# A mixer layer on eight cores: another order of VectorE's last steps, each block's end cut in two, and ScalarE's inverse root

## The chip, the cores and the metric

The kernel runs on the 8 cores of one Trainium2 chip. Each core computes 512 of the 4,096 tokens by itself (and projects the 128 tokens before them once more, as keys and values for its first block); the cores exchange nothing. The metric is device time in microseconds (us) of the slowest core, as the median of the runs shown.

## The reference, cut to what matters

One layer: an RMS norm, one input projection of 1024 to 2,816 columns, two branches (a spatial gate over chunks of 128 tokens, and attention over a window of 128 keys), then one output projection, a second RMS norm and the residual:

```
h = rms_norm(x, pre_g)
proj = h @ w_in
y_a = chunked_spatial_gating(u, vv, ln_g, ln_b, w_s, b_s) * silu(a_z)
y_b = sliding_window_sink_attention(q, k, v, sinks, rel_bias) * silu(b_z)
y = concatenate([y_a, y_b], axis=-1) @ w_out
return x + y * rsqrt(mean(y * y) + NORM_EPS) * post_g
```

The change is in how the last line is computed, and in the work on VectorE and ScalarE that stands just ahead of it.

## The kernel before, in words

All matrix products run on TensorE in float32r. Each operand is split into a high part (a copy by ScalarE, `copy`, L907) and a low part (a subtraction by VectorE), and a product is three matmuls: high by high, high by low, low by high. The order of the work is written out by hand, one list of steps for each engine, and the engines meet only at semaphores. An engine works its list in order: a step that waits holds up all behind it.

**The output projection** (`project_y`, `multiply`, L841) is the last part of TensorE's list. The 512 tokens are four blocks t = 0 to 3 of 128 tokens, taken as pairs p = 0 (blocks 0, 1) and p = 1 (blocks 2, 3). The product of a pair is made of seven products of half size, with sums and differences of the factors ahead of them and sums behind them. `PRODUCTS` is their order, as (product, pair), 12 matmuls of 128x512 each, and its end is

```
PRODUCTS = [..., (6, 0), (6, 1), (5, 0), (5, 1), (2, 0), (4, 0), (4, 1), (3, 0), (2, 1), (3, 1)]
```

Each product waits for the low part of its factor (`factor_lo`, L1522) and, in the first pair, of its weights (`split_w` of VectorE, L1492). A product that builds on a copied sum waits for ScalarE's copy of it: product 5 for `copy_p1_6(p)`, product 4 for `copy_p7(p)`. The weights of products 2, 4 and 3 are split last; those of 2 and 3 come by a DMA of SyncE's queue that is issued once product (1, 1), or (7, 1), is done, and those of 4 are a sum that VectorE makes (`sum_w`, L1482).

**The pieces of y.** Each block's 1024 columns are two pieces of 512. `PIECES` lists the eight in the order in which they are done: 0 is block 1's second half (product (5, 0)), 1 is block 3's second half ((5, 1)), 2 is block 0's first ((2, 0)), 3 block 1's first ((4, 0)), 4 block 3's first ((4, 1)), 5 block 0's second ((3, 0)), 6 block 2's first ((2, 1)), 7 block 2's second ((3, 1)). So the blocks are complete in the order 1, 3, 0, 2 (`FINISHED`). What is done with a piece o:

- `sum_y(o)` (VectorE, L1535): pieces 0, 1, 3 and 4 are still to be added to a copied sum, from PSUM into `y_gained`.
- `square_y(o)` (ScalarE, L1086): the sum of squares of the piece, a Square with an accumulator, which a second instruction reads out into `mean_sq_y`. Behind a block's last piece follows the root (L1091), with the block's other sum (`part_sq_y`) as its bias.
- `sum_squares(o)` (VectorE, L1552): adds the first piece's sum and the epsilon into `part_sq_y`.
- `gain_y(o)` (VectorE, L1545): the piece times `post_gain`, which was halved beforehand.

**A block's end**, `finish(t)` on VectorE: `sum_sq_y` is the whole mean square (L1566); `gain_y` of the block's last piece; the reciprocal of ScalarE's root (L1570); one Newton step, with r for that reciprocal and s for the mean square, as (r*r*s - 3) * r in two instructions (L1572, L1574), whose factor of -1/2 is in `post_gain`; then the residual, in pieces (L1580): `residual(t) = y_gained * rstd_y + residual(t)`. Blocks 1, 3 and 0 have two such pieces of 512 columns, block 2 has one of 512 and two of 256. `link` stands for an instruction that counts up a semaphore on which VectorE then waits, before it reads that result.

**The stores.** Each piece of the residual is stored by SyncE (L509) once it is written, the last but one of block 2 by ScalarE's queue (L1212). A block's residual is in `xs` (blocks 0 and 1) or in a part of `wo_raw` (blocks 2 and 3).

**Names in the rows.** `wide`, `proj_a`, `proj_b` and `pv` are PSUM banks; `p` is a copied sum (`p7`, `p1_6`); `small` holds `sum_sq_y`, `rstd_y` and `newton_y`. `wo_hi`, `wo_step_hi` and `wo` are split weights, `factors` and `factors_last` split factors. `load_root_table` is a small activation behind `square_y(0)` that has ScalarE's table for the root loaded early.

Of the kernel before, what the change touches and what calls it, by code (L numbers as in the profile page):

```python
# [11 lines left out]
ACTF = mybir.ActivationFunctionType  # L12
# [16 lines left out]
def build(nc, x_t, x_rows, halo_mask, pre_g, w_in, ln_g, ln_b, w_spatial, b_spatial, sinks, rel_bias, w_out,  # L29
# [22 lines left out]
    with ctx:  # L52
# [41 lines left out]
        root_y = sb(ctx, "root_y", [P, OWN])  # L94
# [810 lines left out]
        def _(act):  # L905
# [166 lines left out]
            def copy_p1_6(p):  # L1072
                act.wait_ge(multiplied, nth(6, p) + 1)
                copy(p1_6[:, p, :], sum_banks[p]).then_inc(p1_6_copied, 1)

            def square_y(o):
                t, a, e, product = PIECES[o]
                if o in DIRECT:
                    act.wait_ge(multiplied, nth(*product) + 1)
                    source = (first_banks if product[0] == 2 else sum_banks)[t // 2]  # L1080
                else:
                    act.wait_ge(y_summed, SUMMED.index(o) + 1)
                    source = y_gained[:, t, a:e]
                if o:
                    act.wait_ge(y_squared, o)
                act.activation(squares_out[:, 0:e - a], source, ACTF.Square, scale=float(D) ** -0.5,  # L1086
                               accum_out=mean_sq_y[:, o:o + 1]).then_inc(y_squared, 1)
                if o == LAST_PIECE[t]:
                    act.wait_ge(y_squared, o + 1)
                    act.wait_ge(part_sq_set, PART_ORDER.index(t) + 1)  # L1090
                    act.activation(root_y[:, t:t + 1], mean_sq_y[:, o:o + 1], ACTF.Sqrt,  # L1091
                                   bias=part_sq_y[:, t:t + 1]).then_inc(root_set, 1)

            def split_ws():
# [73 lines left out]
            def load_root_table():  # L1168

                act.wait_ge(y_squared, 1)  # L1170
                act.activation(small[:, 3:4], mean_sq_y[:, 0:1], ACTF.Sqrt)

            split_w(1)
            gate_silu()
# [25 lines left out]
            copy_p7(1)  # L1200
            split_w(2)
            copy_p1_6(0)
            copy_p1_6(1)
            split_w(4)
            split_w(3)
            square_y(0)
            load_root_table()
# [7 lines left out]
        def _(dve):  # L1215
            steps = 0

            def link(ins):

                nonlocal steps  # L1220
                steps += 1
                ins.then_inc(dve_steps, 1)
                dve.wait_ge(dve_steps, steps)
# [332 lines left out]
                else:  # L1556
                    link(ins)

            def finish(t):

                f = FINISHED.index(t)
                pieces = [(a, e) for u, a, e in OUT_CHUNKS if u == t]
                last = LAST_PIECE[t]
                dve.wait_ge(y_squared, last + 1)
                dve.wait_ge(part_sq_set, PART_ORDER.index(t) + 1)
# [1 line left out]
                                  ALU.add).then_inc(sum_sq_set, 1)  # L1567
                gain_y(last)
                dve.wait_ge(root_set, f + 1)
                link(dve.reciprocal(root_y[:, t:t + 1], root_y[:, t:t + 1]))  # L1570
                dve.wait_ge(sum_sq_set, f + 1)
                link(dve.scalar_tensor_tensor(out=newton_y, in0=root_y[:, t:t + 1], scalar=root_y[:, t:t + 1],  # L1572
                                              in1=sum_sq_y, op0=ALU.mult, op1=ALU.mult))
                dve.scalar_tensor_tensor(out=rstd_y, in0=newton_y, scalar=-3.0, in1=root_y[:, t:t + 1], op0=ALU.add,  # L1574
                                         op1=ALU.mult).then_inc(rstd_y_set, 1)
                dve.wait_ge(rstd_y_set, f + 1)
                dve.wait_ge(*((late_in, 16) if t == 2 else (xs_in[t % 2], 16 * (t // 2 + 1))))
                dve.wait_ge(y_gained_set, last + 1)
# [123 lines left out]
            split_w(4, 1)  # L1702
            factor_lo(4, 1)
            sum_y(0)
            sum_y(1)
            split_w(3, 0)
            split_w(3, 1)
            factor_lo(3, 0)
            factor_lo(3, 1)
            factor_lo(2, 1)  # L1710
            sum_squares(0)
            gain_y(0)
            sum_squares(1)
# [1 line left out]
            sum_y(3)  # L1715
            sum_squares(2)
            gain_y(2)
            sum_y(4)
            finish(1)
            finish(3)  # L1720
            finish(0)
            sum_squares(6)
            gain_y(6)
            finish(2)


# [39 lines left out]
```

## Time and profile before

| | us |
|---|---|
| runs | 203.36, 203.45, 223.8 |
| median of the runs | 203.45 |
| the profiled execution, device time | 203.62 |
| its span, slowest core (core 5) | 201.3 |
| spans of the other cores | 200.0 to 201.2 |
| TensorE busy in the span | 193.1 |
| VectorE busy | 166.0 |
| ScalarE busy | 128.8 |

The span runs from the first to the last instruction of a core; what lies around it, 2.3 us, is start and end of the launch. The profile is one execution, seen on its slowest core. In its rows PE is TensorE, DVE VectorE, ACT ScalarE, POOL GpSimd, SP SyncE; a "q" behind the name is the engine's queue. L1566 is a line of the kernel before; in the changed kernel lines from 1558 on are numbered otherwise.

### The profile page before, as it was taken

Reading aid. Unit: us, or ns where it says so; the run is one execution under the profiler, and the core shown is the slowest. Engines: PE = TensorE matmul, PEld = TensorE weight load, DVE = VectorE, ACT = ScalarE, POOL = GpSimd, SP = SyncE. Lnnn points to the kernel's source line nnn. Section 1 sums busy time; section 2 is a strip of 40 time slices with the busy share of each in tenths; the row PEclk is TensorE's granted clock in tenths of the full one; section 3 lists DMA queues with packets and bytes.
Section 4 is the critical chain, followed back from the end, with each engine's and each line's share of the span. In section 5 each row is a group of like instructions: output and inputs, shape, how many; then the busy total and the mean of one; then the engine's idle time right before and its main releaser. Section 6 shows DMA issues by size and latency. Waiting matters only on the chain.

```text
span 201.3 us, 2731 instructions; the slowest of 8 cores (200.0 to 201.3 us)
## 1 busy us (share of the span) xinstructions
PE 193.1 (96%) x962; PEld 161.1 (80%) x962; DVE 166.0 (83%) x276; ACT 128.8 (64%) x235; POOL 50.2 (25%) x47
## 2 busy tenths in 40 slices
PE   7999999999999999999999999999999999999950
PEld 6788888888888888887888788878888888888840
DVE  0639959889987998798489988996999699598993
ACT  3459563828999739971999293496648756782330
POOL 1003000003930670060117982847300000000000
PEclk9999999999999999999999999999999999999995
DMA  4889799299976689999780300999500656720264
GB/s 124 220 261 324 208 311 357 73 279 301 140 117 198 148 240 103 103 105 110 176 258 16 104 0 9 238 302 298 199 0 12 199 149 184 202 90 0 79 219 124
DMA packets 18061, 33.12 MB, mean 165 GB/s; under 512 B 1456, under 2 KB 4592, under 8 KB 18048
## 3 DMA queue, kind: packets, MB, share of 16 engines
q1 hardware_dynamic: 16416, 29.80, 52.2%
q0 software_dynamic: 1344, 2.70, 11.4%
q10 hardware_dynamic: 288, 0.46, 0.6%
q8 instruction: 8, 0.13, 0.3%
q14 instruction: 5, 0.04, 0.1%
HBM read 30.33 MB, written 6.82 MB: 185 GB/s over the span
## 4 chain that ended last, share of the span: by engine, by line
PE 92%; DVE 4%; issue 2%; DVEq 0%; POOL 0%; POOLq 0%
PE proj_a L633 22%; PE proj_b L633 22%; PE wide L841 14%; PE wide L697 6%; PE wide L761 4%; PE pv L799 4%; PE pv L700 3%; PE proj_b L641 2%; PE proj_a L697 2%; PE wide L700 2%; PE wide L677 2%; PE wide L627 2%; PE pv L633 1%; PE pv L627 1%; PE proj_b L841 1%
## 5 line engine op out<-in xcount | busy, mean ns | idle before, releaser
L633 PE MATMUL proj_b<-ring,xt 128*128 128x512 f32 x144 | 35.5, 393 | 0.0
L633 PE MATMUL proj_a<-ring,xt 128*128 128x512 f32 x144 | 34.9, 392 | 0.0
L633 PEld LDWEIGHTS proj_a<-ring,xt 128*128 128x128 f32 x144 | 26.7, 188 | 5.4
L633 PEld LDWEIGHTS proj_b<-ring,xt 128*128 128x128 f32 x144 | 26.5, 188 | 5.3
L548 POOL TENSOR_SCALAR_AFFINE_SELECT probs_t<-probs_t 128x512 fp32r<-128x512 f32 x16 | 15.6, 993 | 36.6 <-ACT probs_t L907 33.2
L1301 DVE TENSOR_TENSOR ring<-ring_raw,ring 128x1024 fp32r<-128x1024 f32 x16 | 20.1, 1276 | 1.1 <-ACT ring L907 1.0
L907 ACT ACTIVATE ring<-ring_raw 128x1024 fp32r<-128x1024 f32 x16 | 16.1, 1048 | 0.1
L697 PE MATMUL wide<-xt,wq 128*128 128x512 f32 x54 | 15.3, 392 | 0.0
L633 PE MATMUL proj_a<-xt,ring 128*128 128x512 f32 x48 | 12.7, 396 | 0.0
L999 ACT ACTIVATE probs<-probs,row 128x128 f32<-128x128 f32 x32 | 12.4, 387 | 0.0
L841 PE MATMUL wide<-wo,factor 128*128 128x512 f32 x40 | 11.9, 391 | 0.0
L633 PE MATMUL proj_b<-xt,ring 128*128 128x512 f32 x48 | 11.8, 394 | 0.0
L700 PE MATMUL pv<-wq,xt 128*128 128x256 f32 x54 | 11.5, 281 | 0.0
L697 PEld LDWEIGHTS wide<-xt,wq 128*128 128x128 f32 x54 | 10.2, 189 | 1.6
L907 ACT ACTIVATE xt<-xt_raw,gain 128x640 fp32r<-128x640 f32 (+1 forms) x8 | 6.5, 814 | 6.7 <-DMA xt_raw<-in_x_turned 6.7
L633 PEld LDWEIGHTS proj_b<-xt,ring 128*128 128x128 f32 x48 | 8.9, 188 | 1.8
L907 ACT ACTIVATE wq<-wq_raw 128x768 fp32r<-128x768 f32 (+1 forms) x11 | 7.1, 652 | 4.8 <-DMA wq_raw<-in_w_in 4.5
L1274 DVE TENSOR_TENSOR wq<-wq_raw,wq 128x768 fp32r<-128x768 f32 x6 | 5.7, 951 | 5.4 <-ACT wq L907 5.3
L700 PE MATMUL wide<-wq,xt 128*128 128x256 f32 x36 | 10.1, 280 | 0.0
L841 PE MATMUL wide<-wo,factors 128*128 128x512 f32 x40 | 10.0, 389 | 0.0
L633 PEld LDWEIGHTS proj_a<-xt,ring 128*128 128x128 f32 x48 | 8.5, 188 | 1.4
L700 PEld LDWEIGHTS pv<-wq,xt 128*128 128x128 f32 x54 | 8.9, 188 | 0.8
(210 smaller groups left out, 450.5 us busy)
## 6 DMA issues: line engine op xcount, KB each, us to landing
ring_raw<-in_w_in SPq DMA_DIRECT2D x16, 512.0 KB, 7.0
wo_raw<-in_w_out SPq DMA_DIRECT2D x5, 1024.0 KB, 6.9
wq_raw<-in_w_in SPq DMA_DIRECT2D x6, 384.0 KB, 9.4
xt_raw<-in_x_turned SPq DMA_DIRECT2D x7, 320.0 KB, 8.3
w_sum<-in_w_out SPq DMA_DIRECT2D x2, 1024.0 KB, 18.1
w_sum<-in_w_out POOLq DMA_DIRECT2D x2, 1024.0 KB, 23.5
wo_raw<-w_sum SPq DMA_DIRECT2D x2, 1024.0 KB, 10.8
xs<-in_x_rows SPq DMA_DIRECT2D x2, 512.0 KB, 11.2
```

What stands on the lines that cost most here:

```text
L548: pool.affine_select(out=probs_t[:, 1, part, heads, :], in_=probs_t[:, 0, part, heads, :].bitcast(F32), compare_op=ALU.is_ge, fill=0.0, ba ...
L627: return pe.transpose(target, source, ident[:, :])
L633: ins = pe.matmul(target, stationary(part), moving(w), start=(first and part == 0 and w == 0), stop=(last and part == 1))
L697: pe.matmul(q_banks[j], wq[:, wq_place(k), w, j * P:(j + 1) * P], xt[:, part, k, P:TOKENS], start=False, stop=stop)
L700: last = pe.matmul(kv_banks[slot], xt[:, part, k, token_slice(slot)], wq[:, wq_place(k), w, BW:QKV], start=False, stop=stop and slot >= 2)
L761: last = pe.matmul(wide[:, h // 2, (h % 2) * 2 * P:(h % 2 + 1) * 2 * P], q_stack[:, h, :], moving, start=(part == 0), stop=(part == 1))
L799: last = pe.matmul(pv[0:(2 - part) * HD, g, :], values, probs_t[:, s, part, GH * g:GH * g + GH, :].rearrange("p h q -> p (h q)"), start=(j ...
L841: ins = pe.matmul(target, factor(j, p, part)[:, k, :], (w_hi, w_lo)[w][j][:, k, columns], start=first and k == part == w == 0, stop=k == K ...
L907: return act.activation(target, source, ACTF.Copy, scale=scale)
L999: last = act.activation(probs[:, h, :], probs[:, h, :], ACTF.Exp, bias=neg_max[:, h:h + 1], accum_out=row_sum[:, h:h + 1])
L1274: dve.tensor_tensor(wq[:, wq_place(k), 1, :], wq_raw[:, wq_place(k), 1, :], wq[:, wq_place(k), 0, :].bitcast(F32), ALU.subtract).then_inc( ...
L1301: dve.tensor_tensor(ring_part(ring, g, i, 1), ring_part(ring_raw, g, i, 1), ring_part(ring, g, i, 0).bitcast(F32), ALU.subtract).then_inc( ...
```

## The change

It has four parts.

1. ScalarE computes 1/sqrt(|x|) where it computed sqrt(x) (L1091, and in `load_root_table`), and VectorE's reciprocal is gone.
2. `finish(t)` is two functions. `invert_root(t)` has all up to `rstd_y`, `finish(t)` the residual. `sum_y(4)` stands between the two of block 1; those of the other blocks follow one another.
3. On VectorE the three `factor_lo` steps of (3, 0), (3, 1) and (2, 1) stand ahead of `sum_y(1)` and `split_w(3, ...)`, not behind them.
4. On ScalarE `split_w(4)` stands ahead of `copy_p1_6(1)`.

```diff
@@ square_y
-                    act.activation(root_y[:, t:t + 1], mean_sq_y[:, o:o + 1], ACTF.Sqrt,
+                    act.activation(root_y[:, t:t + 1], mean_sq_y[:, o:o + 1], ACTF.Abs_reciprocal_sqrt,
                                    bias=part_sq_y[:, t:t + 1]).then_inc(root_set, 1)
@@ load_root_table
-                act.activation(small[:, 3:4], mean_sq_y[:, 0:1], ACTF.Sqrt)
+                act.activation(small[:, 3:4], mean_sq_y[:, 0:1], ACTF.Abs_reciprocal_sqrt)
@@ ScalarE's list
             copy_p1_6(0)
+            split_w(4)
             copy_p1_6(1)
-            split_w(4)
             split_w(3)
@@ VectorE
-            def finish(t):
-
+            def invert_root(t):
                 f = FINISHED.index(t)
-                pieces = [(a, e) for u, a, e in OUT_CHUNKS if u == t]
                 last = LAST_PIECE[t]
                 dve.wait_ge(y_squared, last + 1)
                 dve.wait_ge(part_sq_set, PART_ORDER.index(t) + 1)
...
                 gain_y(last)
                 dve.wait_ge(root_set, f + 1)
-                link(dve.reciprocal(root_y[:, t:t + 1], root_y[:, t:t + 1]))
                 dve.wait_ge(sum_sq_set, f + 1)
...
+
+            def finish(t):
+                f = FINISHED.index(t)
+                pieces = [(a, e) for u, a, e in OUT_CHUNKS if u == t]
+                last = LAST_PIECE[t]
                 dve.wait_ge(rstd_y_set, f + 1)
@@ VectorE's list
             sum_y(0)
+            factor_lo(3, 0)
+            factor_lo(3, 1)
+            factor_lo(2, 1)
             sum_y(1)
             split_w(3, 0)
             split_w(3, 1)
-            factor_lo(3, 0)
-            factor_lo(3, 1)
-            factor_lo(2, 1)
...
+            invert_root(1)
             sum_y(4)
             finish(1)
+            invert_root(3)
             finish(3)
+            invert_root(0)
             finish(0)
             sum_squares(6)
             gain_y(6)
+            invert_root(2)
             finish(2)
```

The instructions of VectorE where part 3 moves them; the two rows with `p` are `sum_y(0)` and `sum_y(1)`, the row with `wo_step_hi` is `split_w(3, ...)`, the rows of L1522 are the three `factor_lo`:

```order
 L1522 TENSOR_TENSOR factors_last<-pv,factors_last 128x512 [waits factor_hi_set]
-L1535 TENSOR_TENSOR y_gained<-wide,p 128x512 [waits p7_copied,multiplied] x2
-L1492 TENSOR_TENSOR wo<-wo_raw,wo_step_hi 128x1024 [waits wo_hi_set] x2
+L1535 TENSOR_TENSOR y_gained<-wide,p 128x512 [waits p7_copied,multiplied]
 L1522 TENSOR_TENSOR factors<-factors_raw,factors 128x512 [waits factor_hi_set]
 L1522 TENSOR_TENSOR factors_last<-factors_raw_last,factors_last 128x512 [waits factor_hi_set]
 L1522 TENSOR_TENSOR factors_last<-pv,factors_last 128x512 [waits factor_hi_set]
+L1535 TENSOR_TENSOR y_gained<-wide,p 128x512 [waits p7_copied,multiplied]
+L1492 TENSOR_TENSOR wo<-wo_raw,wo_step_hi 128x1024 [waits wo_hi_set] x2
 L1552 TENSOR_SCALAR part_sq_y<-mean_sq_y 128x1 [waits y_squared]
```

Three rows of L1522 have moved from behind four other instructions into the place between the two sums; nothing was added.

The end of VectorE's list, block 2, in the kernel before; from the row of L1566 on it is `finish(2)`:

```order
L1552 TENSOR_SCALAR part_sq_y<-mean_sq_y 128x1 [waits y_squared]
L1545 TENSOR_TENSOR y_gained<-proj_a,post_gain 128x512 [waits y_squared]
L1566 TENSOR_SCALAR small<-mean_sq_y,part_sq_y 128x1 [waits part_sq_set,y_squared]
L1545 TENSOR_TENSOR y_gained<-wide,post_gain 128x512 [waits y_squared]
L1570 RECIPROCAL root_y<-root_y 128x1 [waits root_set]
L1572 SCALAR_TENSOR_TENSOR small<-root_y,small 128x1 [waits sum_sq_set,dve_steps]
L1574 SCALAR_TENSOR_TENSOR small<-small,root_y 128x1 [waits dve_steps]
L1580 SCALAR_TENSOR_TENSOR wo_raw<-y_gained,small,wo_raw 128x512 [waits y_gained_set,late_in,rstd_y_set]
L1580 SCALAR_TENSOR_TENSOR wo_raw<-y_gained,small,wo_raw 128x256 x2
```

And in the changed kernel:

```order
L1552 TENSOR_SCALAR part_sq_y<-mean_sq_y 128x1 [waits y_squared]
L1545 TENSOR_TENSOR y_gained<-proj_a,post_gain 128x512 [waits y_squared]
L1564 TENSOR_SCALAR small<-mean_sq_y,part_sq_y 128x1 [waits part_sq_set,y_squared]
L1545 TENSOR_TENSOR y_gained<-wide,post_gain 128x512 [waits y_squared]
L1569 SCALAR_TENSOR_TENSOR small<-root_y,small 128x1 [waits sum_sq_set,root_set]
L1571 SCALAR_TENSOR_TENSOR small<-small,root_y 128x1 [waits dve_steps]
L1582 SCALAR_TENSOR_TENSOR wo_raw<-y_gained,small,wo_raw 128x512 [waits y_gained_set,late_in,rstd_y_set]
L1582 SCALAR_TENSOR_TENSOR wo_raw<-y_gained,small,wo_raw 128x256 x2
```

The row of the reciprocal is gone, and its wait for ScalarE's root is now one of the first Newton instruction.

ScalarE, where part 4 moves `split_w(4)` (the two rows `wo<-wo_raw`) into the place between `copy_p1_6(0)` and `copy_p1_6(1)` (the rows `p_6<-wide`):

```order
 L907 ACTIVATE wo_hi<-wo_raw 128x1024 [waits multiplied,ring_in1_2]
 L907 ACTIVATE wo_hi<-wo_raw 128x1024
-L907 ACTIVATE p_6<-wide 128x512 [waits multiplied] x2
+L907 ACTIVATE p_6<-wide 128x512 [waits multiplied]
 L907 ACTIVATE wo<-wo_raw 128x1024 [waits wo_summed,wo_lo_set]
 L907 ACTIVATE wo<-wo_raw 128x1024 [waits wo_summed]
+L907 ACTIVATE p_6<-wide 128x512 [waits multiplied]
 L907 ACTIVATE wo_step_hi<-wo_raw 128x1024 [waits multiplied,ring_in1_3]
 L907 ACTIVATE wo_step_hi<-wo_raw 128x1024
```

The second copy now stands behind two weight copies; the lists of TensorE and SyncE have the same instructions in the same order as before, and so has ScalarE's from `split_w(3)` on, its table loads included.

## Rows read from the trace of the kernel before

**Rows 1.** The page, part 1 (busy us, share of span, instructions).
```profile
PE 193.1 (96%) x962; PEld 161.1 (80%) x962; DVE 166.0 (83%) x276; ACT 128.8 (64%) x235; POOL 50.2 (25%) x47
```

**Rows 2.** The spans and granted clocks of all cores, the slowest.
```profile
core 5: 201.3 us, clock 0.988
```

**Rows 3.** Chain that ended last (start, us, what), where it leaves TensorE.
```profile
180.58 5.45 PE wide L841 x24
...
186.06 0.03 DVE y_gained L1535
```

**Rows 4.** Stretches: length; PE, PEld, DVE, ACT, POOL busy; PEclk, DMA, GB/s.
```profile
190.00:194.20 4.20, 4.18 (x19) 3.13 (x17) 3.99 (x13) 0.69 (x2) 0.00 (x0) 1.00 0.61 216
194.20:201.30 7.10, 0.00 (x0) 0.00 (x0) 4.00 (x11) 0.98 (x3) 0.00 (x0) 0.66 0.47 151
```

**Rows 5.** Timeline of TensorE: start us, us busy (merged), two pieces.
```profile
183.14 2.88 PE L841 MATMUL wide<-wo,factors_last 128*128 128x512 f32 x12
...
193.79 0.39 PE L841 MATMUL wide<-wo_step_hi,factors_last 128*128 128x512 f32 x1
```

**Rows 6.** Timeline of VectorE, its last steps.
```profile
189.36 0.21 DVE L1566 TENSOR_SCALAR small<-mean_sq_y,part_sq_y 128x1 f32<-128x1 f32 x1
...
192.06 0.21 DVE L1566 TENSOR_SCALAR small<-mean_sq_y,part_sq_y 128x1 f32<-128x1 f32 x1
...
194.75 0.14 DVE L1552 TENSOR_SCALAR part_sq_y<-mean_sq_y 128x1 f32<-128x1 f32 x1
194.81 0.68 DVE L1545 TENSOR_TENSOR y_gained<-proj_a,post_gain 128x512 f32<-128x512 f32 x1
195.41 0.20 DVE L1566 TENSOR_SCALAR small<-mean_sq_y,part_sq_y 128x1 f32<-128x1 f32 x1
195.53 0.68 DVE L1545 TENSOR_TENSOR y_gained<-wide,post_gain 128x512 f32<-128x512 f32 x1
196.13 0.15 DVE L1570 RECIPROCAL root_y<-root_y 128x1 f32<-128x1 f32 x1
196.31 0.22 DVE L1572 SCALAR_TENSOR_TENSOR small<-root_y,small 128x1 f32<-128x1 f32 x1
196.57 0.16 DVE L1574 SCALAR_TENSOR_TENSOR small<-small,root_y 128x1 f32<-128x1 f32 x1
196.76 1.54 DVE L1580 SCALAR_TENSOR_TENSOR wo_raw<-y_gained,small,wo_raw 128x512 f32<-128x512 f32 x3
```

**Rows 7.** Timeline of ScalarE, its last steps.
```profile
194.22 0.60 ACT L1086 ACTIVATE squares_out<-wide 128x512 f32<-128x512 f32 x1 [2.03 <-PE wide L841]
194.71 0.19 ACT L1086 ACTIVATION_READ_ACCUMULATOR squares_out<-wide 128x1 f32 x1
194.99 0.29 ACT L1091 ACTIVATE root_y<-mean_sq_y,part_sq_y 128x1 f32<-128x1 f32 x1
```

**Rows 8.** Timeline of VectorE, 163 to 179 us.
```profile
163.69 2.35 DVE L1482 TENSOR_TENSOR wo_raw<-wo_raw 128x1024 f32<-128x1024 f32 x2
...
174.04 2.36 DVE L1492 TENSOR_TENSOR wo<-wo_raw,wo 128x1024 fp32r<-128x1024 f32 x2 [2.24 <-ACT wo L907]
...
177.90 0.69 DVE L1535 TENSOR_TENSOR y_gained<-wide,p 128x512 f32<-128x512 f32 x1 [0.30 <-PE wide L841]
```

**Rows 9.** Timeline of ScalarE, 167 to 180 us.
```profile
167.75 2.01 ACT L907 ACTIVATE wo_hi<-wo_raw 128x1024 fp32r<-128x1024 f32 x2 [0.16 <-DMA wo_raw<-in_w_out]
169.74 0.60 ACT L907 ACTIVATE p<-wide 128x512 f32<-128x512 f32 x1
172.46 0.60 ACT L907 ACTIVATE p<-wide 128x512 f32<-128x512 f32 x1 [2.12 <-PE wide L841]
...
178.37 1.28 ACT L1171 ACT_TABLE_LOAD   x1
179.67 0.20 ACT L1171 ACTIVATE small<-mean_sq_y 128x1 f32<-128x1 f32 x1
```

**Rows 10.** DMA issues (KB, us to landing), 196 to 202 us, the last store.
```profile
out<-wo_raw SPq DMA_DIRECT2D x1, 128.0 KB, 2.5
```

## The prediction

> **What bounds the kernel now.** I read the page's part 1 first: TensorE is busy for 193.1 of the 201.3 us of the span [rows 1, 2], and no other engine comes near. Then the chain of waits, in order of time: it lies on TensorE's products until it leaves them at 186.06 us for VectorE's `sum_y(4)`, and stays on VectorE to the end [rows 3]. So the end is set by VectorE, although TensorE still multiplies. The table by stretches shows both at once: from 190.0 to 194.2 us TensorE is busy for 4.18 of 4.20 us at a granted clock of 1.00, and VectorE for 3.99; behind 194.2 us TensorE does nothing, and 7.1 us of tail remain [rows 4].
>
> The question is therefore what VectorE could do at best once TensorE is done. TensorE's last matmul starts at 193.79 [rows 5] and releases ScalarE's last Square at 194.22; the accumulator is read out by 194.71 + 0.19 = 194.90 us [rows 7]. From there `finish(2)` could begin. It begins with L1566 at 195.41 [rows 6], 0.51 us after that: VectorE is late, with the residual of block 0, and then with `sum_squares(6)` at 194.75 and `gain_y(6)` at 194.81 [rows 6]. Even ScalarE's root waits for this: it starts at 194.99, just behind the end of L1552 at 194.75 + 0.14 = 194.89 [rows 6, 7].
>
> From 195.41 the path is VectorE alone: L1566, 0.12 to the start of `gain_y(7)`, 0.60 to the reciprocal, 0.18 to the first Newton instruction, 0.26 to the second, 0.19 to the residual at 196.76, and 1.54 for its three pieces, until 198.30 [rows 6]. The last store takes 2.5 us to land [rows 10], and with its issue and the wait for it the span ends at 201.3, so 3.0 us behind VectorE.
>
> **The change part by part.**
>
> The reciprocal (part 1). Four instructions of 0.15 us go, one for each block. What one is worth on the path is the step from its start to the next one's start: 196.31 - 196.13 = 0.18 us [rows 6]. In block 2 it counts in full, if the root is there in time. In the other three it makes VectorE less late, 0.18 x 3 = 0.54 us.
>
> The new function on ScalarE is not in the trace. Bounds: a 128x1 activation without a bias operand takes 0.20 [rows 9], the square root with one 0.29 [rows 7], and as the far end such a root together with a table load of 1.28 in front of it takes 1.57 [rows 7, 9]. I take 0.29, the row with the same operands and size. Its cover is `gain_y(7)`: the root would run from 194.94 to 195.23, and VectorE needs it at 195.67 (below), so 0.44 us are to spare. At 1.57 it would be there at 196.51, and 0.84 us late.
>
> The order of table loads decides that bound, since Square and the root alternate on ScalarE. In the profile one load of 1.28 us at 178.37 serves the seven later Squares and all four roots, and the next activation starts 0.02 us behind its end [rows 9]; in the changed kernel's list there is again one load at that place, and none behind it.
>
> The Trainium skill, "ScalarE: Activation LUTs", section "What ACT_TABLE_LOAD costs", gives some 1.28 us for the load plus about 1.38 us for a drain, 2.66 us for each switch. The trace agrees with the load, and shows no gap for a drain here. If the new function were not in one set with Square, a switch by the page would make the root 0.84 + 1.38 = 2.2 us late, an estimate from that page, against 0.84 by the row, and rival (c) below would end at 205.0.
>
> Block 1's end in two halves (part 2). After part 3 VectorE comes to `sum_y(3)` early and waits for product (4, 0), whose end is the start of (4, 1) at 183.14 and some 0.2 us more, so 183.33 [rows 5]. It does `sum_y(3)` until 184.02, then `sum_squares(2)` and `gain_y(2)` beside ScalarE's Square of piece 3, which takes 194.90 - 194.22 = 0.68 from its start to the read-out's end [rows 7]; so `invert_root(1)` starts at some 184.8 and is through at 186.0, where before VectorE stood idle until product (4, 1) let `sum_y(4)` go at 186.06 [rows 3]. So 0.12 + 0.60 + 0.26 + 0.19 = 1.17 us of block 1's end lie in a wait that was there anyway. `sum_y(4)` starts at 186.06 as before; were it a few tenths late, the idle time below would take them. Each later block takes 192.06 - 189.36 = 2.70 us now [rows 6] and 2.70 - 0.18 = 2.52 then. Counting on: `finish(1)` at 186.67, block 3 at 188.00, block 0 at 190.52, `sum_squares(6)` at 193.04 where it is at 194.75 now, and VectorE is free for block 2 at 193.70. The sum of squares of piece 7 comes at 194.90. VectorE thus has 1.2 us of idle time where it was 0.5 late, and the whole of 195.41 - 194.90 goes, less the time of the signal. The trace has no row of just this signal; the nearest is VectorE's L1552, which ends at 194.89, and ScalarE's root, which starts 0.10 later at 194.99 [rows 6, 7]. The bounds are 0 and 0.10, and I take 0.05 between them. L1564 would start at 194.95.
>
> Part 3 moves three low parts of 0.69 us. Ahead of them `sum_y(0)` is free from (5, 0) on, some 175.2 us; they lie in the 2 us before `sum_y(1)`, which waits for TensorE until 177.90 now as then [rows 8]. Cost none. `split_w(3)` follows at 178.5 as before. Product (3, 0), the first that reads any of these, starts behind the end of (4, 1) at 183.14 + 2.72 = 185.86 [rows 5], 5 us later. Without such cover each us would be one of TensorE's.
>
> Part 4 puts two copies of together 2.0 us ahead of `copy_p1_6(1)`. `copy_p1_6(0)` ends at 170.34 and the next copy starts at 172.46, behind a wait of 2.12 us for TensorE [rows 9]. The two fit in: 170.24 + 2.0 = 172.24. Their inputs are ready, since `sum_w(4)` ends at 163.69 + 2.35 = 166.04 [rows 8]. VectorE's `split_w(4)` then does not wait 2.24 us [rows 8], and `split_w(3)` on ScalarE starts earlier by up to 2 us if its DMA has landed. Either way its taker on VectorE stands behind `sum_y(1)`, at 178.5. Gain at the end none, except through the early start of part 2.
>
> **The sum.** L1564 at 194.95 for 195.41: -0.46 (bounds -0.41 to -0.51). Reciprocal in block 2: -0.18. Together -0.64 us on the end of VectorE, 197.66 for 198.30. The stores behind it are the same, and the 512 KB of block 0 leave 1.7 us sooner, which I count as nothing. The profiled execution took 203.62 us; it would take 202.98, span 200.7. The median of the runs is 203.45, 0.17 below the profiled one, so I forecast 202.8 us, 0.3% less. About 2% is what a measurement of this kernel can tell from no change, and this is far below.
>
> **The rivals.**
>
> (a) All that VectorE saves counts. It saves 4 x 0.18 = 0.72, and 1.17 of block 1's end that goes into the wait: 1.89 us, so 203.45 - 1.89 = 201.6. For it: the chain is VectorE's from 186.06 on [rows 3]. Against it: nothing can go before piece 7's squares at 194.90 [rows 7], and no row of TensorE would move. It would need products that end earlier.
>
> (b) Nothing moves, 203.45 or up to 0.2 beside it. For it: the spread between cores and runs, and the last 3.0 us, which are stores. Against it: the path behind 194.90 is short and all its steps are in the rows. It would hold if the signals or the store took back what VectorE gives.
>
> (c) Slower: ScalarE loads a table between piece 7's Square and its root. Place: behind 194.94; price 1.28 us [rows 9]. It decides once the root is more than 0.44 + 0.64 = 1.08 us later than I have it. The root is then 0.84 late, so net 0.84 - 0.64 = +0.20 us, 203.65; if the Square has to load its own back behind its wait for TensorE too, 1.28 more, 204.9. Against it: the one load in the list.
>
> (d) Slower: TensorE waits at product (5, 1) for `copy_p1_6(1)`. (5, 1) starts at 183.14 - 3 x 2.72 = 174.98 [rows 5], so that the two weight copies may end as late as 174.98 - 0.60 = 174.4, against 172.24: 2.1 us of cover. ScalarE's row before them starts at 167.75 after a wait of only 0.16 us for its DMA [rows 9]. With a DMA more than 2.1 us later each further us costs one, on TensorE: 203.4 and up for one that is 2.7 late.
>
> **How the numbers follow.** Forecast 0.80; (a) 0.03; (b) 0.12; (c) 0.02; (d) 0.03. The forecast's own spread is the signal's (0.06) and that of the runs shown near one another, with a few tenths between executions: 202.2 to 203.4. To take in (b) and the low end of (c) the top goes to 203.8; at the bottom 202.0 holds part of the way to (a). Faster by over 2% needs 4.1 us, more than (a) has: 0.01. Slower by over 2% needs (d) on a bad DMA, or something unseen: 0.02. Within 2%: 0.97.
>
> **What would show it.** In the changed profile: an idle time of 1 us or more on VectorE before L1564 of block 2, released by ScalarE; L1564 within 0.1 us of the read-out of piece 7; no reciprocal; L1569 0.60 behind the start of `gain_y(7)`; root instructions of 0.29 and one table load; `sum_y(4)` still released by TensorE near 186.0 with block 1's Newton rows ahead of it; TensorE without a gap, its last matmul where it was against the span's start; the chain on TensorE to 194.2, then ScalarE, then VectorE. I am wrong if TensorE shows idle time between 172 and 176 us, if VectorE has no idle time at 194 us, or if the root grew by over 0.4 us.

## The result, and the profile after

The changed kernel takes 0.9953 times the time of the kernel before, with a 95% interval of 0.9935 to 0.9971; on the 203.45 us shown ahead of the prediction that is 202.5 us, 0.96 us less (0.59 to 1.32). That ratio leaves out the runs, 6 of the changed kernel's 11 and 8 of 11 of the kernel before, in which some cores have a mean granted clock of about 0.86 and which take some 20 us more; with them the medians are 222.49 and 223.42 us.

The page of the changed kernel is that of core 3, whose span and clock are no match for those of before; those of core 5 are:

```profile
core 3: 220.9 us, clock 0.856
...
core 5: 200.2 us, clock 0.995
```

Core 5 is read below; behind the start of ScalarE's last Square, cores 0, 1 and 4 show the same to 0.02 us. First the chain of waits on core 5 (start, us, what; short pieces between are left out):

```profile
188.62 2.72 PE proj_a L841 x12
191.34 2.73 PE wide L841 x12
...
194.10 0.03 ACT squares_out L1086
...
194.59 0.20 ACT squares_out L1086
...
194.82 0.21 DVE small L1564
...
195.55 0.22 DVE small L1569
...
195.99 0.75 DVE wo_raw L1582
```

It stays on TensorE's products up to 194.07, goes through ScalarE's last Square and its read-out, and only then to VectorE. Before, it left TensorE at 186.06 [rows 3]. VectorE's timeline on core 5 shows why:

```profile
183.22 0.69 DVE L1535 TENSOR_TENSOR y_gained<-wide,p 128x512 f32<-128x512 f32 x1 [1.16 <-PE wide L841]
...
184.70 0.21 DVE L1564 TENSOR_SCALAR small<-mean_sq_y,part_sq_y 128x1 f32<-128x1 f32 x1
...
185.68 0.16 DVE L1571 SCALAR_TENSOR_TENSOR small<-small,root_y 128x1 f32<-128x1 f32 x1
185.94 0.69 DVE L1535 TENSOR_TENSOR y_gained<-wide,p 128x512 f32<-128x512 f32 x1
186.55 1.40 DVE L1582 SCALAR_TENSOR_TENSOR xs<-y_gained,small,xs 128x512 f32<-128x512 f32 x2
...
189.03 1.41 DVE L1582 SCALAR_TENSOR_TENSOR wo_raw<-y_gained,small,wo_raw 128x512 f32<-128x512 f32 x2
...
191.52 1.42 DVE L1582 SCALAR_TENSOR_TENSOR xs<-y_gained,small,xs 128x512 f32<-128x512 f32 x2
...
192.92 0.68 DVE L1545 TENSOR_TENSOR y_gained<-proj_a,post_gain 128x512 f32<-128x512 f32 x1
194.82 0.21 DVE L1564 TENSOR_SCALAR small<-mean_sq_y,part_sq_y 128x1 f32<-128x1 f32 x1 [1.22 <-ACT squares_out L1086]
194.95 0.68 DVE L1545 TENSOR_TENSOR y_gained<-wide,post_gain 128x512 f32<-128x512 f32 x1
195.55 0.21 DVE L1569 SCALAR_TENSOR_TENSOR small<-root_y,small 128x1 f32<-128x1 f32 x1
195.79 0.16 DVE L1571 SCALAR_TENSOR_TENSOR small<-small,root_y 128x1 f32<-128x1 f32 x1
195.99 1.54 DVE L1582 SCALAR_TENSOR_TENSOR wo_raw<-y_gained,small,wo_raw 128x512 f32<-128x512 f32 x3
```

`sum_y(4)` starts at 185.94, just when TensorE lets it (8.16 us, three products, ahead of the last release), and `invert_root(1)` from 184.70 on lies ahead of it. Then come the blocks in steps of 2.49 us (2.70 before [rows 6]). Behind `gain_y(6)` at 192.92 VectorE waits 1.22 us for ScalarE's sum of squares; before, it was late at this place [rows 6]. ScalarE's timeline on core 5:

```profile
170.11 2.00 ACT L907 ACTIVATE wo<-wo_raw 128x1024 fp32r<-128x1024 f32 x2
172.34 0.60 ACT L907 ACTIVATE p<-wide 128x512 f32<-128x512 f32 x1 [0.23 <-PE wide L841]
...
176.53 1.28 ACT L1171 ACT_TABLE_LOAD   x1
...
194.10 0.60 ACT L1086 ACTIVATE squares_out<-wide 128x512 f32<-128x512 f32 x1 [2.03 <-PE wide L841]
194.59 0.19 ACT L1086 ACTIVATION_READ_ACCUMULATOR squares_out<-wide 128x1 f32 x1
194.82 0.29 ACT L1091 ACTIVATE root_y<-mean_sq_y,part_sq_y 128x1 f32<-128x1 f32 x1
```

The two copies of `split_w(4)` at 170.11 are over before `copy_p1_6(1)` at 172.34, one table load serves everything behind it, and the inverse root takes 0.29 us, like the square root [rows 7].

One measure serves from here on, since TensorE's last release lies anywhere from 192.7 to 194.3 us, by core and execution, in the profiles of these two kernels (cores with a mean clock above 0.98). The **tail** is the time from the start of ScalarE's last Square, which is TensorE's release, to the end of VectorE. In the kernel before it is 194.22 to 198.30, 4.08 us [rows 6, 7]; in the changed kernel 194.10 to 195.99 + 1.54 = 197.53, 3.43 us. It is 4.08 to 4.09 on all eight cores before and 3.43 on all eight after. A "+" stands for us behind that Square's start. The change is -0.65 us in the tail: L1564 at +0.72 for L1566 at +1.19, 0.47 of it, and 0.18 of the reciprocal.

### The profile page after: what moved, and what is told of

The parts are those of the page before. It is cut to its first block, busy times and chain, and to the rows that moved or that the text cites. A ratio compares the mean times of both kernels' runs of the same rounds, so it can differ in the third digit from the quotient of the medians.

```text
span 220.9 us, 2727 instructions; the slowest of 8 cores (199.8 to 221.0 us)
## 1 busy us (share of the span) xinstructions
PE 213.3 (97%) x962; PEld 180.3 (82%) x962; DVE 166.8 (76%) x272; ACT 128.6 (58%) x235; POOL 44.3 (20%) x47
## 4 chain that ended last, share of the span: by engine, by line
PE 97%; DVE 1%; issue 1%; DVEq 0%; ACT 0%; POOL 0%; POOLq 0%
PE proj_b L633 23%; PE proj_a L633 23%; PE wide L841 15%; PE wide L697 6%; PE wide L761 4%; PE pv L799 4%; PE pv L700 3%; PE proj_a L697 2%; PE proj_b L641 2%; PE wide L700 2%; PE wide L677 2%; PE wide L627 2%; PE pv L633 1%; PE pv L627 1%; PE proj_a L841 1%; PE proj_b L841 1%
## 5 line engine op out<-in xcount | busy, mean ns | idle before, releaser
L633 PE MATMUL proj_b<-ring,xt 128*128 128x512 f32 x144 | 40.7, 436 | 0.0
L633 PE MATMUL proj_a<-ring,xt 128*128 128x512 f32 x144 | 39.7, 433 | 0.0
L633 PEld LDWEIGHTS proj_a<-ring,xt 128*128 128x128 f32 x144 | 30.8, 217 | 6.0
L633 PEld LDWEIGHTS proj_b<-ring,xt 128*128 128x128 f32 x144 | 30.8, 218 | 5.8
L548 POOL TENSOR_SCALAR_AFFINE_SELECT probs_t<-probs_t 128x512 fp32r<-128x512 f32 x16 | 12.5, 779 | 48.4 <-ACT probs_t L907 46.2
L697 PE MATMUL wide<-xt,wq 128*128 128x512 f32 x54 | 17.3, 433 | 0.0
L697 PEld LDWEIGHTS wide<-xt,wq 128*128 128x128 f32 x54 | 11.9, 220 | 1.6
L907 ACT ACTIVATE probs_t<-wide 128x512 fp32r<-128x512 f32 x8 | 4.8, 597 | 12.4 <-PE wide L627 12.3
L1409 DVE TENSOR_TENSOR probs_t<-wide,probs_t 128x512 fp32r<-128x512 f32 x8 | 5.5, 692 | 6.3 <-ACT probs_t L907 6.1
L761 PEld LDWEIGHTS wide<-k_stack,q_stack 128*128 128x128 f32 x64 | 9.2, 221 | 0.4
```

The source lines that it names most:

```text
L548: pool.affine_select(out=probs_t[:, 1, part, heads, :], in_=probs_t[:, 0, part, heads, :].bitcast(F32), compare_op=ALU.is_ge, fill=0.0, ba ...
L633: ins = pe.matmul(target, stationary(part), moving(w), start=(first and part == 0 and w == 0), stop=(last and part == 1))
L697: pe.matmul(q_banks[j], wq[:, wq_place(k), w, j * P:(j + 1) * P], xt[:, part, k, P:TOKENS], start=False, stop=stop)
L761: last = pe.matmul(wide[:, h // 2, (h % 2) * 2 * P:(h % 2 + 1) * 2 * P], q_stack[:, h, :], moving, start=(part == 0), stop=(part == 1))
L907: return act.activation(target, source, ACTF.Copy, scale=scale)
L1409: dve.tensor_tensor(probs_t[:, 0, 1, GH * half:GH * half + GH, :], wide[:, 2 + half, :].rearrange("p (h t) -> p h t", t=P), probs_t[:, 0, ...
```

## The experiments

Theory T says that block 2's end has a floor at +0.72, where piece 7's sum of squares is there, and that VectorE's work ahead of it counts only as far as it makes VectorE later than that.

Each tail is read on all eight cores of one profiled execution. A ratio is the time against that of the kernel before, with its 95% interval; `d4_dummy`, `d1_dummy`, `p2_halves_only` and `t_two_loads` ran once and have none.

### The root alone, the orders alone

The first is the kernel before with this edit:

```diff
-ACTF.Sqrt
+ACTF.Abs_reciprocal_sqrt
...
-                link(dve.reciprocal(root_y[:, t:t + 1], root_y[:, t:t + 1]))
```

> The kernel before with the inverse root from ScalarE and no reciprocal; all orders as before. Measure: the tail, from the start of ScalarE's last Square (TensorE's release) to VectorE's end, which is 4.08 to 4.09 us on all cores before and 3.43 on all cores of the changed kernel. Theory T (a floor: VectorE can start block 2's end 0.73 us behind that Square's start and no sooner, so its lateness of 0.46 goes as soon as it is 0.46 ahead, whatever brings it there): three reciprocals of 0.18 ahead of block 2 are 0.54, more than 0.46, so L1566 at +0.73, tail 3.43, as in the changed kernel; 0.64 us less than before in time, 0.3%. Rival S (the sum of shares: the order gives the 0.46 and the reciprocal its own 0.18): tail 3.90, 0.18 us less. Rival A (all that VectorE saves counts, 4 x 0.18): tail 3.36.

Measured: tail 3.42 to 3.43 on all cores, ratio 0.9961 (0.9946 to 0.9977). VectorE on core 0, then the start of ScalarE's last Square there:

```profile
194.06 0.68 DVE L1545 TENSOR_TENSOR y_gained<-proj_a,post_gain 128x512 f32<-128x512 f32 x1
194.78 0.21 DVE L1566 TENSOR_SCALAR small<-mean_sq_y,part_sq_y 128x1 f32<-128x1 f32 x1
...
195.51 0.21 DVE L1571 SCALAR_TENSOR_TENSOR small<-root_y,small 128x1 f32<-128x1 f32 x1
...
195.95 1.54 DVE L1579 SCALAR_TENSOR_TENSOR wo_raw<-y_gained,small,wo_raw 128x512 f32<-128x512 f32 x3
```

```profile
194.06 0.60 ACT L1086 ACTIVATE squares_out<-wide 128x512 f32<-128x512 f32 x1 [2.03 <-PE wide L841]
```

L1566 is at 194.78, +0.72. That is 0.72 us behind the start of `gain_y(6)`, where without a wait it is 0.60 (194.81 to 195.41 [rows 6]): VectorE reaches the floor 0.12 us early, although the orders are those of before. T's number holds; S (3.90) and A (3.36) do not.

The second is the changed kernel with both lines put back:

```diff
-ACTF.Abs_reciprocal_sqrt
+ACTF.Sqrt
...
+                link(dve.reciprocal(root_y[:, t:t + 1], root_y[:, t:t + 1]))
```

> The changed kernel with Sqrt on ScalarE and the reciprocal on VectorE again; only the orders are new. Theory T: VectorE is ahead of the floor by 1.22 - 0.54 = 0.68 us, so L1564 at +0.73 and the reciprocal's 0.18 behind it: tail 3.43 + 0.18 = 3.61, time 0.47 us less than before, 0.2%. T says that the two halves of the change do not add up: 0.65 for the root alone and 0.47 for the order alone against 0.65 for both. Rival S: tail 3.61 as well, but then the root alone gives 0.18. Rival A: 1.17 us less, tail 2.91.

Measured: tail 3.62 to 3.64, ratio 0.9980 (0.9970 to 0.9989). VectorE on core 0:

```profile
193.21 0.68 DVE L1545 TENSOR_TENSOR y_gained<-proj_a,post_gain 128x512 f32<-128x512 f32 x1
194.69 0.21 DVE L1564 TENSOR_SCALAR small<-mean_sq_y,part_sq_y 128x1 f32<-128x1 f32 x1 [0.80 <-ACT squares_out L1086]
...
195.42 0.15 DVE L1568 RECIPROCAL root_y<-root_y 128x1 f32<-128x1 f32 x1
...
196.05 1.54 DVE L1583 SCALAR_TENSOR_TENSOR wo_raw<-y_gained,small,wo_raw 128x512 f32<-128x512 f32 x3
```

L1564 starts at 194.69, +0.72, behind an idle time of 0.80 us. The reciprocal at 195.42 costs its 0.18. So the root alone gives 0.65, the orders alone 0.46, and both together 0.65: on top of the root, the orders add reserve and not time.

The changed kernel ran beside them once more.

> The changed kernel once more, on the same chip as the others. Theory T: tail 3.43, time 0.64 us less than before, 0.3%. Rival E (the change also does something earlier than the tail, which would make its first comparison's 0.5% the true value): TensorE's last release comes earlier against the span's start than in the kernel before by 0.3 us on the median core, and the time is 1.0 us less.

Measured: tail 3.43 to 3.44, ratio 0.9961 (0.9946 to 0.9976), the same as with the root alone. T's 0.9969 lies inside this interval and that of the first comparison. E's sign seems to be there: TensorE's last release is at 193.5 us in the median of the cores, against 194.1 in the profile of before. But it is at 193.5 for the root alone too, whose lists are those of before up to the last 16 us (but for the function in `load_root_table`), and at 193.9 in `d1_dummy` below, which has the changed kernel's lists up to there. So it moves between executions by more than E asked for, and single profiles can't decide.

The core spans of all runs of this comparison can. Their mean, without the dies on which a core's mean clock is below 0.97, is 200.43 us for the kernel before (18 runs) and 199.76 for the changed one (6 runs): 0.67 us less, with a standard error of 0.10, where T has 0.64 and E 1.0. The same measure gives 0.73 less for the root alone and 0.38 less for the orders alone (0.08 and 0.06), near the 0.65 and 0.46 of their tails. So E's 1.0 us is out, and the span follows the tail.

### The reserve

The changed kernel with four more multiplies, of finished data, just ahead of block 2's end:

```diff
             gain_y(6)
+            for _ in range(4):
+                link(dve.tensor_tensor(y_gained[:, 1, 0:HALF], y_gained[:, 1, 0:HALF], post_gain[:, 0:HALF], ALU.mult))
             invert_root(2)
```

> The same with four such multiplies, 4 x 0.71 = 2.84 us. Theory T: 1.22 + 0.08 of overlap are swallowed, the rest of 1.54 us comes on top: no idle time, tail 4.97, more than before the change. Rival A: tail 6.27. Rival F (the reserve is not where the idle time is): anything else.

Measured: tail 5.02 to 5.03. VectorE on core 0; the row of L1730 holds the four multiplies:

```profile
193.02 0.68 DVE L1545 TENSOR_TENSOR y_gained<-proj_a,post_gain 128x512 f32<-128x512 f32 x1
193.62 2.86 DVE L1730 TENSOR_TENSOR y_gained<-y_gained,post_gain 128x512 f32<-128x512 f32 x4
196.51 0.21 DVE L1564 TENSOR_SCALAR small<-mean_sq_y,part_sq_y 128x1 f32<-128x1 f32 x1
```

They take 2.89 us from start to start, and the tail grows by 1.59 to 1.60. The difference of 1.30 is what the wait had swallowed. T had 4.97, A 6.27. With one multiply:

> The changed kernel with one more multiply of 128x512 on VectorE, of finished data, between gain_y(6) and block 2's end. Such a row takes 0.68 us and a link behind it 0.03. In the changed kernel VectorE idles 1.22 us there. Theory T (a floor at +0.73 behind the start of ScalarE's last Square): the idle time shrinks to 0.5 us and the tail stays 3.43. Rival A (what VectorE has to do counts): tail 4.14.

Measured: tail 3.48 to 3.49. VectorE on core 0, whose last Square starts at 194.17:

```profile
194.95 0.21 DVE L1564 TENSOR_SCALAR small<-mean_sq_y,part_sq_y 128x1 f32<-128x1 f32 x1 [0.68 <-DVE y_gained L1730]
```

0.68 us of idle time are left; the profile puts it down to the linked multiply, which was long done. A (4.14) is out. T is off by 0.05 to 0.06, as it was with four: with a linked instruction just ahead of the wait, L1564 started at +0.78 and not +0.72. What makes this 0.06 was not followed.

### The two halves alone, the moves alone

The kernel before with `finish` cut in two, the reciprocal in its first half:

```diff
+            invert_root(1)
             sum_y(4)
             finish(1)
+            invert_root(3)
             finish(3)
+            invert_root(0)
             finish(0)
...
+            invert_root(2)
             finish(2)
```

> The kernel before with the block ends in two halves and sum_y(4) between block 1's (part 2 alone); square root, reciprocal, VectorE's and ScalarE's other orders as before. Theory T: without part 3 VectorE reaches invert_root(1) at 185.2 and waits for piece 3's squares until 185.4, so sum_y(4) starts some 0.6 us behind TensorE's release and block 3's end 0.7 us earlier than before; 0.7 is more than the 0.46 needed, so L1566 at +0.73 and tail 3.61, like all the orders together. Rival P (part 3 is needed for it): tail 3.7 to 4.08.

Measured: tail 3.62 to 3.63. VectorE on core 0, whose last Square starts at 193.64:

```profile
194.36 0.21 DVE L1564 TENSOR_SCALAR small<-mean_sq_y,part_sq_y 128x1 f32<-128x1 f32 x1 [0.24 <-ACT squares_out L1086]
195.73 1.54 DVE L1583 SCALAR_TENSOR_TENSOR wo_raw<-y_gained,small,wo_raw 128x512 f32<-128x512 f32 x3
```

There are 0.24 us of idle time ahead of block 2's end (0.80 with parts 3 and 4), and `sum_y(4)` 0.58 us behind the release of product (4, 1), where T said some 0.6. P is out. Part 3 is not needed for the gain.

The last of this kind is the kernel before with parts 3 and 4 of the change and nothing else:

```diff
             sum_y(0)
+            factor_lo(3, 0)
+            factor_lo(3, 1)
+            factor_lo(2, 1)
             sum_y(1)
             split_w(3, 0)
             split_w(3, 1)
-            factor_lo(3, 0)
-            factor_lo(3, 1)
-            factor_lo(2, 1)
@@ ScalarE's list
+            split_w(4)
             copy_p1_6(1)
-            split_w(4)
```

> The kernel before with parts 3 and 4 alone: the three low parts ahead of sum_y(1), split_w(4) ahead of copy_p1_6(1). Theory T: VectorE waits for product (4, 0) near 182 us and for (4, 1) for longer than before, since block 1's end still stands behind sum_y(4); from there on all is as before, tail 4.08 and the time the same within 0.1%. Rival M (the moves are worth something by themselves, on TensorE or in the tail): tail under 4.0, or TensorE's last release earlier by 0.3 us on the median core.

Measured: tail 4.08 to 4.09, L1566 at +1.18 to +1.19, as before. On core 3 VectorE waits 1.15 us for product (4, 0) and 1.37 us for (4, 1), where it waited only for the second before, for 0.81 us, and nothing comes of it: ScalarE's last Square starts at 192.76 there, and block 2's end follows 1.19 later.

```profile
193.95 0.20 DVE L1566 TENSOR_SCALAR small<-mean_sq_y,part_sq_y 128x1 f32<-128x1 f32 x1
```

M's first sign is not there. Its second is there by its letter, and proves nothing: on cores 0 to 3 the last release is at 192.8 to 194.0, 193.6 in the median, but so it is for the root alone (193.5), which has no moves. No ratio came from these runs, but the mean core span as above did: 200.3 us (6 runs) against 200.4 (11 runs), a difference of 0.05 with a standard error of 0.12. M is not borne out.

### The root's cover, and what a table load costs

```diff
+                    if t == 2:
+                        act.activation(small[:, 3:4], mean_sq_y[:, 0:1], ACTF.Exp)
                     act.activation(root_y[:, t:t + 1], mean_sq_y[:, o:o + 1], ACTF.Abs_reciprocal_sqrt,
```

> The changed kernel with a one-column Exp on ScalarE between the last Square and its root, so that a table load goes ahead of the Exp and another ahead of the root. Theory T with the row's price (1.28 a load, 0.20 for the Exp, no drain): the root ends at +0.72 + 1.28 + 0.20 + 1.28 + 0.29 = +3.8 instead of +1.01, VectorE's first Newton instruction starts there instead of at +1.45, tail 5.8. With a drain of 1.38 at each load, as the page on ScalarE has it: tail 8.6. Rival H (a load is done while ScalarE would wait anyway, so the first is hidden): tail 4.5.

Measured: tail 5.81 to 5.82. ScalarE on core 0, then VectorE's first Newton instruction there:

```profile
193.95 0.60 ACT L1086 ACTIVATE squares_out<-wide 128x512 f32<-128x512 f32 x1 [2.03 <-PE wide L841]
...
194.66 1.28 ACT L1092 ACT_TABLE_LOAD   x1
195.95 0.20 ACT L1092 ACTIVATE small<-mean_sq_y 128x1 f32<-128x1 f32 x1
196.16 1.28 ACT L1093 ACT_TABLE_LOAD   x1
197.45 0.29 ACT L1093 ACTIVATE root_y<-mean_sq_y,part_sq_y 128x1 f32<-128x1 f32 x1
```

```profile
197.78 0.22 DVE L1571 SCALAR_TENSOR_TENSOR small<-root_y,small 128x1 f32<-128x1 f32 x1 [2.30 <-ACT root_y L1093]
```

Each load takes 1.28 us and the next activation follows 0.01 us later, so a switch costs 1.29 here. The drain of 1.38 us that the expectation takes from the Trainium skill ("ScalarE: Activation LUTs", "What ACT_TABLE_LOAD costs") does not show; the measurement decides. The Newton instruction starts at +3.83 instead of +1.45. This is the price that rival (c) of the prediction had for a load in this place: it is real, and the changed kernel has no such load.

### Further down: without the Newton step

```diff
-                dve.tensor_scalar(sum_sq_y, mean_sq_y[:, last:last + 1], part_sq_y[:, t:t + 1], None,
-                                  ALU.add).then_inc(sum_sq_set, 1)
                 gain_y(last)
                 dve.wait_ge(root_set, f + 1)
-                dve.wait_ge(sum_sq_set, f + 1)
-                link(dve.scalar_tensor_tensor(out=newton_y, ...
-                dve.scalar_tensor_tensor(out=rstd_y, ...
...
-                    dve.scalar_tensor_tensor(out=residual(t)[:, a:e], in0=y_gained[:, t, a:e], scalar=rstd_y,
+                    dve.scalar_tensor_tensor(out=residual(t)[:, a:e], in0=y_gained[:, t, a:e], scalar=root_y[:, t:t + 1],
```

> The changed kernel without the sum of squares on VectorE and without the two Newton instructions of each block; the residual takes ScalarE's inverse root as it is, and the post gain is not halved. It leaves out the refinement of the root. Theory T: in block 2 gain_y starts at the floor, +0.73, the root is there at +1.01, the residual starts 0.60 behind the gain at +1.33 where it was at +1.89: tail 2.87, another 0.56 us less, 1.2 us less than before, 0.6%. Rival R (the root is late once its cover is thin, or its signal takes longer than 0.3): residual later than +1.40. Of the root's own accuracy neither says anything.

The factor of -1/2 goes out of `post_gain` with them. Measured: tail 3.18 to 3.19, ratio 0.9947 (0.9934 to 0.9960). VectorE on core 0, then ScalarE's last Square and root there:

```profile
194.57 0.69 DVE L1545 TENSOR_TENSOR y_gained<-wide,post_gain 128x512 f32<-128x512 f32 x1 [1.95 <-ACT squares_out L1086]
195.39 1.54 DVE L1574 SCALAR_TENSOR_TENSOR wo_raw<-y_gained,root_y,wo_raw 128x512 f32<-128x512 f32 x3
```

```profile
193.75 0.60 ACT L1086 ACTIVATE squares_out<-wide 128x512 f32<-128x512 f32 x1 [2.03 <-PE wide L841]
...
194.47 0.29 ACT L1091 ACTIVATE root_y<-mean_sq_y,part_sq_y 128x1 f32<-128x1 f32 x1
```

T missed: 2.87 was expected. `gain_y(7)` starts at +0.82, not +0.73, and the residual 0.82 behind it, not 0.60. R blames the root, though it ends at 194.47 + 0.29 = 194.76, 0.63 us before the residual starts. The next kernel tells the two apart; it lets the first piece of the residual go before `gain_y(7)` is through:

```diff
-                dve.wait_ge(y_gained_set, last + 1)
+                dve.wait_ge(y_gained_set, last if t == 2 else last + 1)
                 for a, e in pieces:
+                    if t == 2 and a == HALF:
+                        dve.wait_ge(y_gained_set, last + 1)
```

> The kernel without the Newton step (e5_no_newton), in which block 2's residual waits for gain_y(7) only ahead of its second piece; its first piece needs gain_y(6) alone. It leaves out the refinement of the root. In e5 the residual started 0.82 us behind the start of gain_y(7), not 0.60. Theory W (0.22 of this is the wait for the end of VectorE's own last multiply, which the Newton instructions had hidden): the first piece starts 0.60 behind the gain, at +1.42, tail 2.96 instead of 3.18. Rival R (the root from ScalarE is what comes late): residual at +1.64 and tail 3.18 as in e5. Time: 1.1 us less than before, 0.55%.

Measured: tail 2.95 to 2.97. VectorE on core 0, whose last Square starts at 193.56:

```profile
194.38 0.69 DVE L1545 TENSOR_TENSOR y_gained<-wide,post_gain 128x512 f32<-128x512 f32 x1 [1.94 <-ACT squares_out L1086]
194.98 1.53 DVE L1576 SCALAR_TENSOR_TENSOR wo_raw<-y_gained,root_y,wo_raw 128x512 f32<-128x512 f32 x3
```

The residual follows 0.60 behind the multiply. W holds: 0.22 us were the wait for VectorE's own result, which the Newton instructions had hidden. So leaving out the sum and the Newton step gave 0.25 where 0.56 was expected: 0.22 went into this wait, and 0.09 into the later start of `gain_y(7)`. No ratio came from these runs, so it ran again:

> e6_late_wait once more, for its time; it leaves out the refinement of the root. Theory W: tail 2.96 against 4.08, so 1.12 us less than the kernel before, ratio 0.9945. Rival X (something behind VectorE's end, the stores, takes part of it back): ratio above 0.997 with the tail at 2.96.

Measured: tail 2.95 to 2.96, ratio 0.9944 (0.9921 to 0.9967), where T had 0.9945. X is out. This kernel has the shortest tail of all here, but leaves out the refinement of the root; its ratio is no different from that of `e5_no_newton` within the intervals.

### Less in front of the last multiply

> The changed kernel, in which block 2's whole mean square is added by ScalarE behind its root and not by VectorE ahead of gain_y(7). Theory T: VectorE saves the step of 0.12 between the two, tail 3.31. Rival G (as in e5, gain_y(7) starts at +0.82 and not +0.72 when it is the first behind the wait, so that the 0.12 is nearly used up): first Newton instruction at +1.42 instead of +1.45, tail 3.40. Rival L (the sum from ScalarE is late: it ends at +1.2 to +1.3 and its signal takes another 0.1): first Newton instruction later than +1.45.

```diff
+                    if t == 2:
+                        act.activation(sum_sq_y, mean_sq_y[:, o:o + 1], ACTF.Identity,
+                                       bias=part_sq_y[:, t:t + 1]).then_inc(sum_sq_set, 1)
@@ VectorE, invert_root
-                dve.tensor_scalar(sum_sq_y, mean_sq_y[:, last:last + 1], part_sq_y[:, t:t + 1], None,
-                                  ALU.add).then_inc(sum_sq_set, 1)
+                if t != 2:
+                    dve.tensor_scalar(sum_sq_y, mean_sq_y[:, last:last + 1], part_sq_y[:, t:t + 1], None,
+                                      ALU.add).then_inc(sum_sq_set, 1)
```

Measured: tail 3.40 to 3.41. VectorE on core 0, then ScalarE:

```profile
194.77 0.69 DVE L1548 TENSOR_TENSOR y_gained<-wide,post_gain 128x512 f32<-128x512 f32 x1 [1.31 <-ACT squares_out L1086]
195.38 0.21 DVE L1573 SCALAR_TENSOR_TENSOR small<-root_y,small 128x1 f32<-128x1 f32 x1
```

```profile
193.96 0.60 ACT L1086 ACTIVATE squares_out<-wide 128x512 f32<-128x512 f32 x1 [2.03 <-PE wide L841]
...
194.88 0.28 ACT L1094 ACTIVATE small<-mean_sq_y,part_sq_y 128x1 f32<-128x1 f32 x1
```

G holds: the multiply starts at +0.81, the first Newton instruction at +1.42. Of the 0.12 saved, 0.09 is lost again in a later start. The kernel keeps the refinement and has a tail 0.02 to 0.03 shorter than the changed kernel's, too little to be seen in a time.

One thing was not tried: `gain_y(7)` beside ScalarE's Square. Both read the same PSUM bank, and in every kernel here the one waits for the other. The Trainium skill ("PSUM — Partial Sum Buffer", "PSUM bank collisions raise a hardware error") states that two engines must not access one bank in the same quadrant of partitions at once, two reads included; no run here shows it.

## Why the prediction was right and where it was wrong

**The sum.** It forecast -0.64 us in VectorE's end: L1564 at 194.95 for 195.41, and 0.18 of the reciprocal. On all cores the tail is 0.65 shorter, L1564 at +0.72 (forecast +0.73), the reciprocal 0.18. As a time 0.3% was forecast and 0.5% measured (0.29 to 0.65), 0.4% (0.24 to 0.54) in the second comparison. Both intervals hold the forecast's 0.31%. The prediction said that a measurement here can tell only some 2% from no change; these intervals are some 0.2% wide to each side.

**Part 2 and the idle time.** `invert_root(1)` from 184.8 to 186.0 was forecast, and it ran from 184.70 to 185.84 on core 5; 1.2 us of idle time ahead of block 2 was forecast, 1.22 came. The experiments show it as a reserve: of 2.89 us of extra work 1.30 cost nothing.

**The root and the table load.** 0.29 us as chosen, one load, cover of 0.44. Rival (c)'s price of 1.28 for a load was measured too, at the place where it would have counted.

**Parts 3 and 4** cost and gave nothing, as said. But the prediction let them stand as what gives part 2 its early start ("Gain at the end none, except through the early start of part 2"). That is true of the reserve alone: part 2 has the whole gain of the orders without them (`p2_halves_only`).

**What the prediction left unsaid.** It came to the 0.46 under part 2 and gave the reciprocal 0.18 in the sum, although it had itself that three reciprocals ahead of block 2 are 0.54. Since 0.54 is more than 0.46, part 1 alone does all of it (`e1_root_only`). The sum was right and its reading by parts was not.

**Rivals.** (a) is out by the changed kernel's own tail, which is 0.65 shorter and not 1.89, and by `d1_dummy`; (b) by the ratio, whose interval ends at 0.9971; (d) did not happen: ahead of `copy_p1_6(1)` ScalarE still waited 0.23 us for TensorE on cores 0, 1, 4 and 5, and TensorE is busy for all 4.00 us from 172 to 176 us there. (c) did not happen either, by the one table load.

**The step that failed** is how the numbers follow. The predicted 202.8 us and the range of 202.0 to 203.8 miss the 222.49 us of the changed kernel's median. The range took the median of three runs as the level and the spread from the two that lay near one another, "with a few tenths between executions". The third, 223.8, was in the table; nothing was said of it, and no case stood for a median that falls there (slower by over 2% had a chance of 0.02, for (d) or "something unseen"). With 6 of 11 runs of that kind the median fell among them; one fewer, and it would have been one of the others, which are 202.51 to 202.69. This says nothing of the change, since the kernel before has such runs too; what sets them off was not looked into.

## What to carry to other kernels

When the chain of waits ends on an engine that has been late for a while, ask for the floor: the first moment at which its last piece of work could start if it had nothing else to do. Lateness counts once, so several savings ahead of the floor don't add up, and one that covers the lateness does as much as all together. What stands behind the floor counts too, but often for less than its own length, since a shorter path lays bare waits that it had hidden: here 0.56 us of instructions gave 0.25, and 0.12 gave 0.03. One of these waits was for the engine's own last result.

## What the runs showed of the hardware

- ScalarE's inverse root of one column with a bias takes 0.29 us, as its square root does, and needed no table load beside Square.
- VectorE can start an independent instruction 0.60 us behind the start of a 128x512 multiply of 0.69 us, but one that waits for that multiply's result only 0.82 behind its start (`e5_no_newton`).
- Behind the same wait, a 128x1 instruction of VectorE started at +0.72, a 128x512 multiply from PSUM at +0.81 to +0.82 (`e5_no_newton`, `v1_sum_on_scalar`).
- From VectorE's end to the end of the span, with the same stores, it takes 2.5 to 3.3 us, by core and execution; this spread of 0.8 us is larger than what the change gives, so that one execution's span can't show the change.
